# S5 channels of a hybrid diffusion layer: products by tiles of 128 tokens, regrouped by chunk through memory

## What was changed

The channels are formed by the 5 tiles of 128 tokens, 8 products each, with the tile's 128 successive columns of `hT` as stationary operand. ScalarE copies a result to one of two tiles `pct` and stores it to a new tensor in memory, `pcD`, token by token. At the end of SyncE's list in `attend`, behind `matD` and `lagD`, 8 loads (one for each position in the chunk) bring it back as `k.pc`, chunk by partition; a piece that lies together in both is one group's 16 channels. TensorE waits for all 8 before its first product in `scan`, and `project` ends only when the stores have landed.

```diff
@@ project
+    pct = [sb(f"pc_tile{i}", [P, D_C]) for i in range(2)]
+    pc_sent = [sem(f"pc_sent{i}") for i in range(2)]
...
-    jobs += [("v", t) for t in range(NT)] + [("pc", s) for s in range(4)]
+    jobs += [("v", t) for t in range(NT)] + [("pc", t) for t in range(NT)]
...
-               ("in", 3): ("v", NT - 1), ("in", 4): ("pc", 3)}
+               ("in", 3): ("v", NT - 1), ("in", 4): ("pc", NT - 1)}
@@ project, sync (after the loads of Vw)
+        for par in range(2):
+            sp.wait_ge(pc_sent[par], 16 * ((NT + 1 - par) // 2))
@@ project, scalar
             elif kind == "pc":
-                act.activation(k.pc[0:NC, :, 2 * i:2 * i + 2, :].rearrange("p g s c -> p s g c"),
-                               src[0:NC, :].rearrange("p (s g c) -> p s g c", s=2, c=CH), ACT.Copy).then_inc(acc_taken, 1)
+                if i >= 2:
+                    act.wait_ge(pc_sent[i % 2], 16 * (i // 2))
+                act.activation(pct[i % 2][:, :], src[:, 0:D_C], ACT.Copy).then_inc(acc_taken, 1)
+                act.wait_ge(acc_taken, n + 1)
+                act.dma_start(k.pcD[i * P:(i + 1) * P, :], pct[i % 2][:, :]).then_inc(pc_sent[i % 2], 16)
@@ project, tensor
-        def channels(w, s2):
-            out = begin("pc", s2)
-            for s in (2 * s2, 2 * s2 + 1):
-                for kk in range(KD):
-                    last = pe.matmul(out[0:NC, (s % 2) * D_C:(s % 2 + 1) * D_C], lhsT=hT[:, kk, s:TOK:Q],
-                                     rhs=w[:, kk, 0:D_C], start=(kk == 0), stop=(kk == KD - 1))
+        def channels(w, t):
+            out = begin("pc", t)
+            for kk in range(KD):
+                last = pe.matmul(out[:, 0:D_C], lhsT=hT[:, kk, t * P:(t + 1) * P], rhs=w[:, kk, 0:D_C],
+                                 start=(kk == 0), stop=(kk == KD - 1))
             end(last)
...
-        for s2 in range(4):
-            channels(w, s2)
+        for t in range(NT):
+            channels(w, t)
@@ attend, sync (after the loads of matD and lagD)
+        for s in range(Q):
+            sp.dma_start(k.pc[0:NC, :, s, :], k.pcD.rearrange("(i s) (g c) -> s i g c", s=Q, c=CH)[s]).then_inc(k.pc_in, 16)
@@ scan, tensor
+        pe.wait_ge(k.pc_in, 16 * Q)
         for n in range(3):
             channels(n)
@@ build
+        k.pcD = dram("pcD", [TOK, D_C])
...
+        k.pc_in = sem("pc_in")
```

## The program it belongs to

```python
h = _rmsnorm(x, p['g_pre_mix']) * (1 + sc1) + sh1
pa, pq, pk, pv, pc = jnp.split(h @ p['w_in'], IN_SPLITS, axis=-1)
...
ya = _chunk_mlp(pa, p['sgu_g'], p['w_sp'], p['b_sp'])
yb = _nat_attn(q, k, v, ck, cv, p['rpb'])          # context tokens: _ctx_attn
yc, _ = _s5(pc, p, h0)
...
def _s5(pc, p, h0):
    u = pc.astype(f32).reshape(b_, l_, SSM_G, SSM_CH)        # 16 groups of 16 channels
    h_f = _diag_scan(lam_bar[0], einsum('blgc,gpc->blgp', uc, b_bar[0]), h0[:, 0])
    h_b = flip(_diag_scan(lam_bar[1], flip(einsum('blgc,gpc->blgp', uc, b_bar[1])), h0[:, 1]))
    y = real(einsum(h_f, c_mat[0])) + real(einsum(h_b, c_mat[1])) + ssm_d * u
    ...
mixed = jnp.concatenate([ya, yb, yc], axis=-1) @ p['w_out']
x = x + g1 * _rmsnorm(mixed, p['g_post_mix'])
# then a mixture of 64 experts (8 per token) and a shared one, which fills the rest of the span
```

## The kernel as it stood

| | |
|---|---|
| median of 3 runs | 1383.93 us (1375.8 to 1389.8) |
| profiled execution | 1377.02 us, span 1375.3 us |
| TensorE matmul busy | 1269.9 us, 92% of the span |
| VectorE / ScalarE / GpSimd busy | 539.8 / 315.0 / 320.9 us |
| mean granted TensorE clock | 0.956 of full speed |
| `project` (to the last products of the spatial gate) | start to about 277 us |
| `attend` | about 278 to 342 us |
| `scan` | from about 343 us |

### One profiled run, no edit

One profiled execution on the slowest core, in us unless ns is written; L12 is line 12 of the kernel. 1 busy time (PEld: TensorE's weight loads), 2 busy tenths in 40 slices (PEclk: granted clock), 3 DMA queues, 4 the chain that ended last, 5 costly groups with the idle time before them and its releaser, 6 DMA issues. The chain is left out here.

```text
span 1375.3 us, 26784 instructions
## 1 busy us (share of the span) xinstructions
PE 1269.9 (92%) x8878; PEld 722.6 (53%) x8878; DVE 539.8 (39%) x1726; ACT 315.0 (23%) x675; POOL 320.9 (23%) x390
## 2 busy tenths in 40 slices
PE   4998999968989949899999999999999999999666
PEld 3543744846854534455555555555555555555322
DVE  1273267368724424332222323232222223232168
ACT  4121011156222221122222222222222222222111
POOL 4021140041010000133333333333333333333101
PEclk9799799989999969999999999999999999999878
DMA  9856633480446160473498598999999999773295
GB/s 355 267 146 179 214 129 123 155 230 1 148 139 252 46 245 0 168 292 139 186 409 334 219 414 347 415 364 414 386 414 405 385 415 376 274 313 130 73 431 223
DMA packets 98345, 349.10 MB, mean 254 GB/s; under 512 B 22661, under 2 KB 27924, under 8 KB 78976
## 3 DMA queue, kind: packets, MB, share of 16 engines
q1 hardware_dynamic: 76400, 300.31, 57.0%
q0 software_dynamic: 21040, 46.67, 9.3%
q10 hardware_dynamic: 864, 1.57, 0.3%
HBM read 484.32 MB, written 46.87 MB: 386 GB/s over the span
## 5 line engine op out<-in xcount | busy, mean ns | idle before, releaser
L1958 PE MATMUL banks<-rings,hT 128*64 128x256 f32 x3712 | 420.3, 379 | 3.0 <-ACT hT L1848 1.2
L1958 PEld LDWEIGHTS banks<-rings,hT 128*64 128x64 f32 x3712 | 265.7, 137 | 186.4 <-issue 68.7
L1981 PE MATMUL banks<-downs,hT 128*64 128x512 f32 x928 | 222.6, 601 | 1.0 <-issue 0.4
L1821 POOL DMA_INDIRECT h<-h2D,toks x117 | 118.2, 1010 | 427.0 <-DVE kept L1885 407.8
L1848 ACT ACTIVATE hT<-banks 128x512 f32<-128x512 f32 x116 | 69.3, 597 | 375.2 <-PE banks L1945 375.2
L1834 POOL DMA_INDIRECT yD<-hT,dest x116 | 118.0, 1017 | 131.8 <-ACT hT L1862 130.0
L1918 DVE COPY hT<-banks 128x128 f32<-128x128 f32 x116 | 33.8, 291 | 285.1 <-PE banks L1969 285.1
L1862 ACT ACTIVATE hT<-banks,gain 128x512 f32<-128x512 f32 x116 | 79.7, 687 | 180.6 <-PE banks L1981 180.6
L1981 PEld LDWEIGHTS banks<-downs,hT 128*64 128x64 f32 x928 | 56.6, 137 | 68.2 <-issue 68.2
L1875 DVE COPY info<-wparts 128x20 bf16 x118 | 21.4, 181 | 155.3 <-issue 154.2
L1605 PE MATMUL banks<-rings,mixedT 128*128 128x512 f32 x160 | 71.1, 604 | 3.7 <-PEq L2138 3.7
(11 more groups left out here) (453 smaller groups left out, 1467.3 us busy)
## 6 DMA issues: line engine op xcount, KB each, us to landing
rings<-w_e_gate SPq DMA_DIRECT2D x116, 1024.0 KB
rings<-w_e_up SPq DMA_DIRECT2D x116, 1024.0 KB
downs<-w_e_down SPq DMA_DIRECT2D x116, 1024.0 KB
rings<-w_ada SPq DMA_DIRECT2D x12, 2048.0 KB, 11.1
rings<-yD SPq DMA_DIRECT2D x8, 2048.0 KB, 17.2
rings<-w_in SPq DMA_DIRECT2D x4, 2048.0 KB, 12.3
rings<-matD SPq DMA_DIRECT2D x3, 2048.0 KB, 15.2
matD<-rings SPq DMA_DIRECT2D x2, 2048.0 KB, 10.2
```

The lines of the kernel that those rows point to most:

```text
L1821: pool.indirect_dma_start(out=xg[u], out_offset=None, in_=k.h2D, bounds_check=2 * TOK - 1, oob_is_err=False, in_offset=bass.IndirectOffset ...
L1958: last = pe.matmul(bank[par][h * SB:(h + 1) * SB, 0:F].rearrange("p (x f) -> p x f", x=2), lhsT=lhsT, rhs=w[:, kk, :, h * FH:(h + 1) * FH] ...
L1981: last = pe.matmul(bank[4 + par][h * SB:(h + 1) * SB, :], lhsT=hidT[par][:, kk, :], rhs=down[:, kk * D + h * 512:kk * D + (h + 1) * 512], ...
```

## Timing with the edit

The edit saved 0.79% of the run time.

| | before | after |
|---|---|---|
| median, 20 runs each | 1385.18 us (1374.84 to 1389.80) | 1372.03 us (1367.81 to 1377.25) |
| profiled execution | 1377.02 us, span 1375.3 us | 1376.71 us, span 1374.9 us |
| mean granted TensorE clock of that execution | 0.956 | 0.948 |

The ratio is 0.9921, with a 95% interval of 0.9904 to 0.9939. Of 1385.18 us that is 10.9 us (8.4 to 13.3 us), where the forecast had about 10. The two medians lie 13.2 us apart, near the upper end of that interval.

A forecast was written before the change was run, and what follows sets the result against it. TensorE was taken to bound the projection's end: 10.4 us saved, about 1 us added for the last store, and the loads back hidden, for a net gain of about 10 us. Forecast 1374 us, range 1363 to 1394.

The forecast's parts named there:

- 80 records of 0.217 us are 17.4 us: S5 channels in the projection: 24 of 64 products go, leaving 80 matmul records at 0.217 us, so TensorE loses 10.4 us.
- All of it shortens the projection: End of the projection, bounded by TensorE: the whole 10.4 us taken from the channels should shorten it.
- VectorE's operand for the gate comes earlier too: Gate after the channels: its square root moves with the second channel tile, about 7 us earlier, so VectorE stays ahead.
- About 1 us for the last store to land: End of the gate: a tile's last store lands beside value loads issued by 262 us, adding about 1 us.
- The loads are issued by about 317 us: SyncE's queue behind lagD: 10,240 pieces of 64 B take 24 us from about 293, hidden before the scan at 333 us.
- The other side: Scan's start: 64 B reads at 5.7 ns each take 58 us from 298 us, delaying it from 333 to 356; kernel 1397 us.
- Nothing behind the scan absorbs the gain: After the scan's start: TensorE carries the rest, so the net gain of about 10 us, 0.7%, remains.

## Looking back

### Why the prediction was right

The main cause of the measured outcome is the 24 products that TensorE no longer does: 8 products for each of the 8 positions within a chunk make 64 of them for the S5 channels, 8 for each of 5 tiles of 128 tokens make 40. TensorE's stretch for the channels falls from 27.79 to 17.43 us, 10.36 us, and the kernel over its runs gains 10.9 us (8.4 to 13.3). With 24 products put back in the new form the kernel took 1384.62 us beside 1385.51 us before the change, ratio 0.9987 (0.9963 to 1.0010): the gain comes from their number, and what the rest of the change does lies between 5.1 us less and 1.4 us more. Two later measurements of kernels with the change gave somewhat larger gains, 14.3 us (10.7 to 17.7) with the loads cut in two and 15.0 us (10.0 to 20.0) for the changed kernel once more; whether anything beyond the products' 10.4 us stands behind them is not shown.

Point by point:

- *80 records of 0.217 us are 17.4 us, so 10.4 us leave TensorE.* Right: 17.43 us measured. A record costs the same with 128 stationary columns as with 80 (17.43 / 80 = 0.218 us against 27.79 / 128 = 0.217), with 256 columns moving past them in either; so the same channels come out of fewer products.
- *All of it shortens the projection, since TensorE sets its end and VectorE's operand for the gate comes earlier too.* Right: the gate's products follow the channels without a gap, and their operand was ready 4.2 us ahead (262.79 against 267.03 us). From the first product of the channels to the first of the attention are 31.22 us before (246.51 to 277.73) and 20.86 us after (249.76 to 270.62), 10.36 us less.
- *About 1 us for the last store to land before the stage may end.* This term was too large; it measured 0. Taken off the 10.4 us it leaves 9.4, which the forecast gave as about 10; the two slips nearly cancel. From the end of the channels to the first product of the attention are 3.43 us in both traces (274.30 to 277.73, and 267.19 to 270.62 us): the store lands while the gate is multiplied and applied.
- *The loads are issued by about 317 us, since a piece of 64 B takes 2.4 ns, and so they are hidden.* The conclusion was right and the size too large, an error to the safe side: they were issued by 305.9 us, 1.2 ns a piece, and had ended by 308.9 us. The price came from stores of 256 pieces, whose issue took 0.61 us each, and was carried over as one per piece. It is not: the new loads carry 1,280 pieces, and the shortest issue among them took 0.623 us. With the channels still formed by position and only the way through memory added, the kernel took 1385.54 us, ratio 1.0006 (0.9984 to 1.0029): no price of the way shows, and one above 4.0 us is excluded.
- *The other side: the reads drain no faster than 5.7 ns a piece, hold the scan until 356 us, and the kernel takes 1397 us.* This did not come. That rate belonged to the lagD reads, whose pieces have 512 B and go to 16 partitions a load, where the new loads write 80; for the pieces of 64 B it was four times too slow by the 1.4 ns that they took from the first issue on, and six times by the 0.94 ns once the lagD reads were through. Whether size or partitions make the difference was not tested. With pieces of 32 B, 20,480 of them still ended at 318.9 us, 16 us before the scan, and the kernel kept its gain (1371.57 us). The Trainium skill, "DMA: Bandwidth & Descriptors", section "Why small descriptors are slow (HBM only)", says that each packet carries a fixed overhead; the traces agree, since a packet of half the size kept its DMA engine for 8.4 ns in place of 10.3 (50.5% of 16 engines over 19 us and 18,263 packets, 68.5% over 8 us and 8,532), and the same bytes in pieces of half the size took 26.0 us in place of 14.8 us.
- *Nothing behind the scan absorbs the gain.* Right over the runs, and not to be read from the one pair of traces: there the changed kernel's scan took 68.6 us against 60.7 us, because TensorE ran part of it at 1.2 GHz, and the spans differ by 0.4 us only. Two further kernels show that this doesn't come with the gain: with the loads cut in two, and the change otherwise in full, the scan took 60.7 us at a clock of 0.97 although it began as early, and with the products put back it took 67.0 us at 0.85 while the kernel was as fast over its runs as before. Why one execution meets the lower clock and another not stays open.

### What to carry to other kernels

A product's price here did not depend on how much of the stationary side was used (0.217 us with 80 columns, 0.218 us with 128), so fill the stationary side: count the products, not their operands' sizes, and look whether a layout that costs products can be restored by a transfer instead. Here such a transfer showed no price: before the change SyncE's queue had nothing to issue from 302.9 us until the scan began at 343.3, and the loads fell into that gap; measure such a gap in the timeline before, and size a transfer in small pieces by their number. When a gain of one per cent is no larger than the spread of a kernel's own runs (1374.84 to 1389.80 us before the change), two traces are to be compared by stage, and the total only over many runs.

### What the runs showed of the hardware

- Small pieces read from memory into SBUF on SyncE's queue went at 0.94 ns each for 64 B and 1.04 ns each for 32 B, all engines together, once the reads ahead of them were through (1.4 and 1.3 ns from the first issue on); the bytes made no difference at these sizes. The lagD reads ahead, of 512 B into 16 partitions a load, had gone at 5.7 ns each in the kernel before.
- Issuing a load of 1,280 such pieces took 0.623 us at the least in the changed kernel's first trace and 0.599 us in its second; issuing a store of 256 took 0.608 us in the kernel before.
- A weight load of 80 columns that lie 8 apart took 223 to 227 ns, longer than one of 128 successive columns (190 ns). At one matmul per 217 ns the loads of the old form filled their stretch (27.59 of 27.60 us), those of the new form did not (15.16 of 17.20 us). They did not set the pace all the same: with the shorter loads a matmul still took 218 ns. The Trainium skill, "TensorE: Matmul & The Clock Gate", section "LDWEIGHTS (loading the stationary operand)", gives the time of such a load by its number of columns; these rows, the first from the kernel before and the second from the changed one (ns min/median/max), do not agree, and the measurement decides:

```profile
L775 PEld LDWEIGHTS banks<-rings,hT x128: 223/225/227, 246.1 to 273.7; 128*80 128x80 f32 x128
```

```profile
L781 PEld LDWEIGHTS banks<-rings,hT x80: 190/190/190, 249.3 to 266.6; 128*128 128x128 f32 x80
```

- The same scan took from 60.7 to 68.6 us in six traces, by the granted clock (0.97 down to 0.82).
